# Expert gathers and VectorE steps taken in pairs in a two-layer hybrid model with a PEER expert layer

## The diff under test

GpSimd now issues, for every even step, two u gathers and then two v gathers. VectorE makes two dots on even steps (for this step and the next) and two additions on odd steps. The work, the rings, the lag and the places of `feed` are the same.

```diff
@@ -535,24 +535,31 @@
             meet(pool, n, [xd_ready, r_ready, t1_ready, iota_ready])
 
             def peer(layer):
-                for i in range(STEPS + LAG):
+                def row_of_u(i):
+                    k = layer * STEPS + i
+                    if i % CSEL == 0 or i < CSEL and i % TOPK == 0:
+                        pool.wait_ge(idx_ready, n.take(idx_ready))
+                    if i >= RING:
+                        pool.wait_ge(u_done, k - RING + 1)
+                    pool.sem_inc(u_go, 1)
+                    pool.indirect_dma_start(u_buf[k % RING], None, a["u"], bass.IndirectOffsetOnAxis(
+                        ids[:, i:i + 1], 0)).then_inc(u_full[k % RING], 16)
+
+                def row_of_v(s):
+                    k = layer * STEPS + s
+                    if s >= RING:
+                        pool.wait_ge(v_done, k - RING + 1)
+                    pool.sem_inc(v_go, 1)
+                    pool.indirect_dma_start(v_buf[s % RING], None, a["v"], bass.IndirectOffsetOnAxis(
+                        ids[:, s:s + 1], 0)).then_inc(v_full[s % RING], 16)
+
+                for i in range(0, STEPS + LAG, 2):
                     if i < STEPS:
-                        k = layer * STEPS + i
-                        if i % CSEL == 0 or i < CSEL and i % TOPK == 0:
-                            pool.wait_ge(idx_ready, n.take(idx_ready))
-                        if i >= RING:
-                            pool.wait_ge(u_done, k - RING + 1)
-                        pool.sem_inc(u_go, 1)
-                        pool.indirect_dma_start(u_buf[k % RING], None, a["u"], bass.IndirectOffsetOnAxis(
-                            ids[:, i:i + 1], 0)).then_inc(u_full[k % RING], 16)
+                        row_of_u(i)
+                        row_of_u(i + 1)
                     if i >= LAG:
-                        s = i - LAG
-                        k = layer * STEPS + s
-                        if s >= RING:
-                            pool.wait_ge(v_done, k - RING + 1)
-                        pool.sem_inc(v_go, 1)
-                        pool.indirect_dma_start(v_buf[s % RING], None, a["v"], bass.IndirectOffsetOnAxis(
-                            ids[:, s:s + 1], 0)).then_inc(v_full[s % RING], 16)
+                        row_of_v(i - LAG)
+                        row_of_v(i - LAG + 1)
                 meet(pool, n, [])
 
             peer(0)
@@ -1687,32 +1694,39 @@
                     tt(x_res[:, tile, :], x_res[:, tile, :], src, ALU.add).then_inc(res_ready, n.post(res_ready))
                     dve.wait_ge(res_ready, n.own(res_ready))
 
+                def u_step(i):
+                    k, g = layer * STEPS + i, i // TOPK
+                    dve.wait_ge(u_full[k % RING], n.take(u_full[k % RING], 16))
+                    v_.tensor_tensor_reduce(out=u_buf[k % RING], in0=u_buf[k % RING], in1=h_row[:, i // P, :],
+                                            scale=1.0, scalar=0.0, op0=ALU.mult, op1=ALU.add,
+                                            accum_out=dots[:, g % 2, i % TOPK:i % TOPK + 1]).then_inc(
+                        u_done, n.post(u_done))
+                    if i % TOPK == TOPK - 1:
+                        dve.wait_ge(u_done, n.own(u_done))
+                        dve.sem_inc(a_dots, n.post(a_dots))
+
+                def v_step(s):
+                    w = wts[:, s // TOPK % 3, s % TOPK:s % TOPK + 1]
+                    dve.wait_ge(v_full[s % RING], n.take(v_full[s % RING], 16))
+                    if s % P == 0:
+                        ins = v_.tensor_scalar(y_acc[:, :], v_buf[s % RING], w, None, ALU.mult)
+                    else:
+                        dve.wait_ge(v_done, n.own(v_done))
+                        ins = stt(y_acc[:, :], v_buf[s % RING], w, y_acc[:, :], ALU.mult, ALU.add)
+                    ins.then_inc(v_done, n.post(v_done))
+                    if s % P == P - 1:
+                        dve.wait_ge(v_done, n.own(v_done))
+                        gated_rows(lambda h: y_acc[:, h * 512:(h + 1) * 512], h_row[:, s // P, :])
+
                 def expert_step():
                     i = done[0]
                     done[0] += 1
-                    if i < STEPS:
-                        k, g = layer * STEPS + i, i // TOPK
-                        dve.wait_ge(u_full[k % RING], n.take(u_full[k % RING], 16))
-                        v_.tensor_tensor_reduce(out=u_buf[k % RING], in0=u_buf[k % RING], in1=h_row[:, i // P, :],
-                                                scale=1.0, scalar=0.0, op0=ALU.mult, op1=ALU.add,
-                                                accum_out=dots[:, g % 2, i % TOPK:i % TOPK + 1]).then_inc(
-                            u_done, n.post(u_done))
-                        if i % TOPK == TOPK - 1:
-                            dve.wait_ge(u_done, n.own(u_done))
-                            dve.sem_inc(a_dots, n.post(a_dots))
-                    if i >= LAG:
-                        s = i - LAG
-                        w = wts[:, s // TOPK % 3, s % TOPK:s % TOPK + 1]
-                        dve.wait_ge(v_full[s % RING], n.take(v_full[s % RING], 16))
-                        if s % P == 0:
-                            ins = v_.tensor_scalar(y_acc[:, :], v_buf[s % RING], w, None, ALU.mult)
-                        else:
-                            dve.wait_ge(v_done, n.own(v_done))
-                            ins = stt(y_acc[:, :], v_buf[s % RING], w, y_acc[:, :], ALU.mult, ALU.add)
-                        ins.then_inc(v_done, n.post(v_done))
-                        if s % P == P - 1:
-                            dve.wait_ge(v_done, n.own(v_done))
-                            gated_rows(lambda h: y_acc[:, h * 512:(h + 1) * 512], h_row[:, s // P, :])
+                    if i % 2 == 0 and i < STEPS:
+                        u_step(i)
+                        u_step(i + 1)
+                    if i % 2 == 1 and i >= LAG:
+                        v_step(i - LAG - 1)
+                        v_step(i - LAG)
                     g, rest = divmod(i - (LAG - WAIT), TOPK)
                     if rest == 0 and 0 <= g < GROUPS_16:
                         gated_weights(g)
```

## The computation

```python
def peer(x, q_w, keys, u, v):
    ...
    def block(xb):
        ...
        idx = jnp.take_along_axis(cidx, pos, axis=-1)
        g = jax.nn.softmax(top, axis=-1).astype(xb.dtype)
        a = jax.nn.gelu(jnp.einsum('td,thkd->thk', xb, u[idx]))
        return jnp.einsum('thk,thkd->td', g * a, v[idx])
```

## The kernel as it stood

| | us |
|---|---|
| median of 3 runs | 3533.15 |
| lowest, highest | 3530.65, 3533.28 |
| profiled execution, its own time | 3536.72 |
| its span in the trace | 3535.0 |
| TensorE matmuls busy | 3198.8 (90%) |
| VectorE busy | 2728.9 (77%) |
| GpSimd busy | 1406.2 (40%) |
| ScalarE busy | 950.4 (27%) |
| 512 dots (L1696): busy, mean | 624.6, 1.223 |
| 508 additions (L1270): busy, mean | 653.4, 1.286 |
| idle before dots, before additions | 105.0, 151.9 |
| gathers' queue, share of the 16 transfer engines | 40.5% |
| block loads' queue, share | 29.8% |

### One profiled run, no edit

One profiled execution on the slowest core, in us unless ns is written; L12 is line 12 of the kernel. 1 busy time (PEld: TensorE's weight loads), 2 busy tenths in 40 slices (PEclk: granted clock), 3 DMA queues, 4 the chain that ended last, 5 costly groups with the idle time before them and its releaser, 6 DMA issues. The chain is left out here.

```text
span 3535.0 us, 37012 instructions
## 1 busy us (share of the span) xinstructions
PE 3198.8 (90%) x12618; PEld 2151.3 (61%) x12618; DVE 2728.9 (77%) x5093; ACT 950.4 (27%) x2064; POOL 1406.2 (40%) x1341
## 2 busy tenths in 40 slices
PE   6999999979999989999798896899989999699895
PEld 4555555544688878766464332588878766565342
DVE  5688888870699989997898643499989997799663
ACT  2233333330121137300362001221117500164000
POOL 0133233220022355447656641022355546656561
PEclk8999999989999989999899998999999999899997
DMA  5222222232558899999999994367899999999994
GB/s 219 89 102 96 101 96 95 102 109 82 196 179 301 302 374 326 356 370 400 392 350 376 409 397 147 125 220 251 299 357 344 338 383 387 405 351 358 409 400 171
DMA packets 247148, 951.36 MB, mean 269 GB/s; under 512 B 28080, under 2 KB 28208, under 8 KB 241712
## 3 DMA queue, kind: packets, MB, share of 16 engines
q0 software_dynamic: 147456, 536.94, 40.5%
q1 hardware_dynamic: 97488, 390.04, 29.8%
q10 hardware_dynamic: 2016, 22.02, 1.7%
HBM read 942.60 MB, written 6.29 MB: 268 GB/s over the span
## 5 line engine op out<-in xcount | busy, mean ns | idle before, releaser
L546 POOL DMA_INDIRECT mod_row<-in_u,ids x512 | 618.4, 1208 | 1171.7 <-DVE dots L1696 779.2
L1168 PE MATMUL psum<-v_blk,w_blk 128*128 128x512 f32 x2048 | 928.5, 604 | 48.4 <-DMA v_blk<-in_v 43.1
L891 PE MATMUL psum<-h_d,u_blk 128*128 128x256 f32 x4096 | 928.1, 385 | 27.7 <-DMA u_blk<-in_ut 21.2
L891 PEld LDWEIGHTS psum<-h_d,u_blk 128*128 128x128 f32 x4096 | 783.2, 193 | 172.4 <-issue 36.6
L1270 DVE SCALAR_TENSOR_TENSOR y_acc<-v_ring,wts,y_acc 128x1024 f32<-128x1024 f32 x508 | 653.4, 1286 | 151.9 <-DMA v_ring<-in_v,ids 144.9
L554 POOL DMA_INDIRECT v_ring<-in_v,ids x512 | 580.7, 1134 | 366.0 <-DVE y_acc L1270 219.4
L1696 DVE CUSTOM_DVE_ANT_0 mod_row<-mod_row,h_row 128x1024 f32<-128x1024 f32 x512 | 624.6, 1223 | 105.0 <-DMA mod_row<-in_u,ids 100.0
L1168 PEld LDWEIGHTS psum<-v_blk,w_blk 128*128 128x128 f32 x2048 | 384.9, 193 | 503.6 <-issue 405.2
L891 PE MATMUL psum<-h_t,w_blk 128*128 128x512 f32 (+1 forms) x1152 | 426.3, 527 | 0.0
L812 ACT ACTIVATE o<-iota,tab_t 128x128 f32<-128x128 f32 x1024 | 313.0, 388 | 223.5 <-PE psum L1185 223.4
L891 PEld LDWEIGHTS psum<-h_t,w_blk 128*128 128x128 f32 x1152 | 218.0, 192 | 181.5 <-issue 171.6
(11 more groups left out here) (217 smaller groups left out, 3005.8 us busy)
## 6 DMA issues: line engine op xcount, KB each, us to landing
u_blk<-in_ut SPq DMA_DIRECT2D x256, 512.0 KB, 6.3
v_blk<-in_v SPq DMA_DIRECT2D x256, 512.0 KB, 6.8
w_blk<-in_mod_wt SPq DMA_DIRECT2D x80, 512.0 KB, 3.4
w_blk<-in_q_w SPq DMA_DIRECT2D x12, 2048.0 KB, 8.9
w_blk<-in_xbc_w ACTq DMA_DIRECT2D x7, 2048.0 KB, 7.9
w_blk<-in_mod_w SPq DMA_DIRECT2D x4, 2048.0 KB, 11.1
w_blk<-in_out_w SPq DMA_DIRECT2D x4, 2048.0 KB, 7.8
mod_row<-in_u,ids POOLq DMA_INDIRECT x512, 7.7
```

The source lines that it names most:

```text
L546: pool.indirect_dma_start(u_buf[k % RING], None, a["u"], bass.IndirectOffsetOnAxis(ids[:, i:i + 1], 0)).then_inc(u_full[k % RING], 16)
L891: ins = mm(dst, lhs(j), rhs(j), start=(j == 0), stop=(j == k - 1))
L1168: ins = mm(psum[:, 4 + 2 * t + h, :], w_blk[:, V_SLOTS[i], t * P:(t + 1) * P], v_blk[:, k % DRING, h * 512:(h + 1) * 512], start=(i == 0), ...
```

## Expected

VectorE and TensorE were taken to bound the kernel in turns. Per layer 3.8 + 3 + 1.2 less 1.5 us absorbed gave 6.5 us, for two layers 13 us: 3546 us, between 3530 and 3564.

## Timing with the edit

Change in run time: +0.74%.

The kernel after takes 3558.99 us (median of 8 runs, 3542.14 to 3561.9), against 3531.9 us (8 runs) for the kernel before on the same chips. The ratio is 1.0074, with a 95% interval of 1.0056 to 1.0091: slower by 26 us, between 20 and 32 us. The profiled execution took 3560.54 us, its span is 3558.8 us, 23.8 us more than before.

A forecast was written before the change was run, and what follows sets the result against it.

The forecast's parts named there:

- The stall: In each pair of additions into y_acc, the second waits for the first: 0.19 us more VectorE time a pair.
- How many of the stalls count: Before each layer's second gate part: about 20 pairs up to the starved stretch (3.8 us), perhaps a third of 51 (3 us).
- What full transfer engines absorb: In the starved stretch before the second gate part, transfer engines at share 1.00 absorb 1.5 us of the loss per layer.
- The shorter lead of the second gather: Where latency rules, a pair's second gather loses 0.25 us a step; some 10 steps, 2.5 us, half counted: 1.2 us a layer.
- The way to the other side: Full transfer engines swallow VectorE's extra time, block loads feed TensorE's last stage sooner: about 3524 us; chance of faster 0.14.

## Looking back

### Why the prediction was right in its direction and half too small

**Main cause.** Two additions into the same accumulator now follow each other, and the program lets VectorE start the second only when the first has finished. That is 0.19 us a pair (2.59 us against 2.40 us). With the same orders of gathers and steps, but the second addition writing elsewhere, so that half of the terms are left out of the sum, the pair took 2.39 us and the kernel 3539.01 us instead of 3558.99 us: 20 of the 26 us went away with the dependence. The other 6 us (interval 1 to 12 us) belong to the pairing itself. The time is lost from dot 32 to dot 160 of each layer, 64 pairs or 12.2 us of stalls: that stretch grew by 10.2 us in the first layer and by 12.8 us in the second, 23.0 of the profiled execution's 23.8 us. Without the dependence it was shorter again by 9.3 and 5.0 us, so 14.3 of the 23.0 us are the stalls', and 8.7 us, 7.7 of them in the second layer, stay with the pairing.

The forecast was 13 us more; it is 26 us.

**The stall (right).** The prediction took 0.19 us from six additions in a row at the end of a layer. The new pairs show the same.

**How many of the stalls count (wrong in size).** The prediction counted about 37 of the 71 pairs that a layer has ahead of its second gate part, 6.8 us: all between the first gate part and the stretch in which VectorE waits for gathers, and a third of the others. Measured, the dependence cost 20 us in two layers, 10 us a layer, or some 53 pairs. The trace shows loss from the start of the additions on: 3.1 us by dot 96 of the first layer and 8.9 us (19.5 - 10.6) between dots 32 and 96 of the second. Before the change the chain of waits there, from 2450 to 2770 us, ran for over four fifths through TensorE's matmuls, but VectorE was nearly full beside it: busy for 291.90 of 319 us, and in the first layer for 464.29 of the 500 us from 1100 to 1600 us. TensorE, VectorE and ScalarE feed each other in that stretch, and a chain names one of several paths that can be nearly as long.

```profile
1100.00:1600.00 500.00, 477.31 (x2226) 388.73 (x2225) 464.29 (x969) 157.01 (x360) 226.31 (x207) 0.98 0.93 342
2449.30:2768.30 319.00, 301.16 (x1538) 265.50 (x1537) 291.90 (x588) 127.07 (x294) 145.11 (x128) 0.97 0.92 333
```

(The rows give the busy us of TensorE, its weight loads, VectorE, ScalarE and GpSimd before the change.)

**What full transfer engines absorb (not clear).** 1.5 us a layer was set off for the stretch ahead of the second gate part in which VectorE waits for gathers. From dot 144 to dot 160, which lie there, the lag rose from 9.2 to 10.2 us in the first layer and fell from 25.2 to 23.4 us in the second. Such differences of one trace neither bear the term out nor refute it.

**The shorter lead of the second gather, and the pairing itself (too small, and by another way).** The prediction added 1.2 us a layer, 2.4 us in all, for gathers that come later. The pairing without the dependence cost 6 us, but VectorE's waits for gathers did not grow: 244.9 us before, 234.9 us after, 241.0 us without the dependence. The order of gathers does matter when it doesn't match the steps: with only the gathers in pairs the kernel took 3546.25 us, 15 us more than before, as the waits for v gathers rose from 144.9 to 230.4 us while those for u gathers fell from 100.0 to 30.1 us. In the whole change both engines have the same order.

**The way to the other side.** The extra time was not swallowed by the transfer engines, and TensorE did not end its last stage sooner: VectorE's wait for it at the layers' ends stayed at 100 us.

**TensorE's clock (not in the prediction).** In the stretch that lost the time TensorE sat idle longer, 31.8 and 32.8 us instead of 25.7 and 23.6 us, and its mean granted clock was 0.97 instead of 0.98. Over the whole execution the clock was 0.9516 in the mean of the 8 runs of the change, 0.9551 in 28 runs of the kernel before, and 0.9544 in the 10 runs without the dependence. Among the 28 runs of the kernel before, a run with a clock lower by 0.001 took some 3.0 us longer. So about 10 of the 26 us go together with the lower clock, by an estimate from these runs. The clock comes back when the dependence goes, so it is no cause of its own beside it; whether it lengthens what the stalls begin, or only goes with it, no run here separates.

**What stays open.** Plain waits put into the kernel before, with nothing paired, came through by half: 34 us of stalls made it 19 us slower and 68 us made it 37 us slower. The 142 pairs ahead of the second gate parts, 142 x 0.19 = 27 us, cost 20 us. From dot 32 to dot 160 alone, in one trace each, the shares are alike: 31 us of plain stalls lengthened the two stretches by 15.8 us and 61 us by 36.7 us, 52% and 60%, and the pairs' 24.3 us by 14.3 us, 59%. So these traces give no sign that a stall between two additions comes through more fully than one after an addition. The shares by the kernels' times, 54% and 74%, differ by no more than the intervals of those times allow. By which wait the pairing costs its 6 us is not shown.

### What to carry to other kernels

An instruction that needs nothing from its neighbour, put between two links of an accumulation, hides the time for which the second link must wait. Before grouping like with like, count the dependent neighbours it makes, and multiply by the extra start-to-start time that the trace shows where such neighbours already stand. When an engine is over nine tenths busy beside a nearly full TensorE, count half or more of its added time as reaching the end (54% to 74% here), even where the chain of waits names the other engine. And give the issuer and the user of a ring the same order: the issuer's alone in pairs cost 15 us, while both in pairs, once the dependence was gone, cost 6 us.

### What the runs showed of the hardware

An addition of 128x1024 f32 with an independent successor lets it start after 1.20 us, before its own 1.28 us are over. A wait for its completion ahead of the next instruction raises that to 1.32 us, and a second addition into the same accumulator starts after 1.39 us. So the price of waiting is 0.12 us in one form and 0.19 us in the other; what makes the further 0.07 us was not tried. The Trainium skill, page "VectorE: DVE Perf Modes", section "The DRAIN you can't avoid", says of a chain of eight copies that a semaphore after each costs nothing extra. For additions of 128x1024 f32 this case's trace differs: a wait for the end of each addition cost 0.12 us, and with 568 waits, half of them after additions and half after dots, the kernel was 37 us slower. For these instructions the measurement decides.
